# Attention outputs transposed by DMA instead of TensorE, the gate applied in place one unit later, value slices 66 columns wide

## What was changed

The four TensorE transposes of a unit are replaced by one DMA transpose, issued by SyncE from `otm` (now two buffers) straight into `m2`. The gate is then applied in place in `m2`, after the next unit's softmax work. The value matmuls read and write 66 columns rather than 96, and a bank of `pv` is released by the division rather than by the gate. The order of items on TensorE, VectorE and SyncE is rewritten to fit, and the halves of the loads and stores are issued apart, between the transposes.

```diff
         def pe_pv(pe, n, u):
...
-            reader["pv"] = [("v_bm", (n, u))]
+            reader["pv"] = [("v_otm", (n, u))]
...
-                        ins = pe.matmul(pv[:, o:o + 96], lhsT=P[:, u % 2, k:k + 128],
-                                        rhs=vx[:, base + kb, g * 66:g * 66 + 96], start=(kb == 0), stop=(kb == 1))
+                        ins = pe.matmul(pv[:, o:o + 66], lhsT=P[:, u % 2, k:k + 128],
+                                        rhs=vx[:, base + kb, g * 66:g * 66 + 66], start=(kb == 0), stop=(kb == 1))
...
-        def pe_tr(pe, n, u):
-            pe.wait_ge("v_otm", (n, u))
-            pe.wait_ge("g_const", "ident")
-            for c in range(4):
-                ins = pe.transpose(out=tv[:, c // 2, (c % 2) * 128:(c % 2 + 1) * 128], in_=otm[:, c * 128:(c + 1) * 128],
-                                   identity=identb[:])
-            ins.then_inc("p_t", (n, u))
...
         def pe_b(pe):
...
                 if n > 0:
-                    pe_out(pe, n - 1, 0)
-                    pe_out(pe, n - 1, 1)
+                    for c in range(3):
+                        pe_out(pe, n - 1, c)
                 pe_scores(pe, n, 1)
...
-                for u in range(1, 8):
...
+                for u in range(8):
+                    if n > 0 and u < 3:
+                        pe_out(pe, n - 1, (3, 4, 6)[u])
...
                     if u >= 4 and n < 15:
                         pe_q(pe, n + 1, 2 * u - 7)
+                    if u < 6:
+                        pe_scores(pe, n, u + 2)
+                    if n > 0 and u in (1, 2):
+                        pe_out(pe, n - 1, 3 + 2 * u)
                     if 3 <= u < 7 and n < 15:
                         pe_q(pe, n + 1, 2 * u - 6)
...
+                    if u < 7:
+                        pe_pv(pe, n, u + 1)
...
-                    pe_tr(pe, n, u)
...
         def dve_post(dve, n, u):
...
-            if pn >= 0:
-                dve.wait_ge("p_t", (pn, pu))
+            if (n, u) >= (0, 2):
+                before = (n, u - 2) if u > 1 else (n - 1, u + 6)
+                dve.wait_ge("d_tr%d" % (u % 2), before)
...
         def dve_bm(dve, n, u):
-            blk, g = u // 2, u % 2
-            dve.wait_ge("p_t", (n, u))
-            dve.wait_ge("a_bz", (n, 4 * g + 3))
-            if n > 1:
-                dve.wait_ge("p_bo", (n - 2, 7))
...
+            dve.wait_ge("d_tr%d" % (u % 2), (n, u))
+            dve.wait_ge("a_bz", (n, 4 * (u % 2) + 3))
+            m = quarter(m2, n, u)
+            dve.tensor_tensor(out=m, in0=m, in1=quarter(z2, n, u), op=ALU.mult).then_inc("v_bm", (n, u))
...
         def vector_b(dve):
...
                     dve_post(dve, n, u)
                     if u < 7:
                         dve_pT(dve, n, u + 1)
-                    if u not in (0, 7):
-                        dve_bm(dve, n, u)
+                    if u > 0:
+                        dve_bm(dve, n, u - 1)
...
+        def sp_tr(sp, n, u):
+
+            sp.wait_ge("v_otm", (n, u))
+            if n > 1:
+                sp.wait_ge("p_bo", (n - 2, 7))
+            sp.dma_start_transpose(out=quarter(m2, n, u), in_=otm[:, u % 2, :]).then_inc("d_tr%d" % (u % 2), (n, u), 16)
+
         def sync_b(sp):
...
             for n in range(16):
                 sp_r(sp, 2 * n)
                 if n == 0:
                     sp_r(sp, 1)
+                sp_tr(sp, n, 0)
                 if 0 < n <= 8:
                     sp_q(sp, 2 * (n - 1))
+                for u in (1, 2):
+                    sp_tr(sp, n, u)
+                if 0 < n <= 8:
                     sp_q(sp, 2 * (n - 1) + 1)
                     sp_r(sp, 2 * n + 1)
+                for u in (3, 4, 5):
+                    sp_tr(sp, n, u)
                 if n < 14:
-                    sp_n(sp, n + 2)
+                    sp_n(sp, n + 2, 0)
+                sp_tr(sp, n, 6)
                 if n > 8:
                     sp_q(sp, 2 * (n - 1))
+                sp_tr(sp, n, 7)
+                if n < 14:
+                    sp_n(sp, n + 2, 1)
+                if n > 8:
                     sp_q(sp, 2 * (n - 1) + 1)
                     sp_r(sp, 2 * n + 1)
```

More of the change, by code:

```diff
@@ L72, in matmul, with dma_start_transpose @@
         return Issued(self, self.eng and self.eng.matmul(*a, **k))
-    def transpose(self, *a, **k):
-        return Issued(self, self.eng and self.eng.transpose(*a, **k))
+    def dma_start_transpose(self, *a, **k):
+        return Issued(self, self.eng and self.eng.dma_start_transpose(*a, **k))
     def activation(self, *a, **k):
@@ L105, in reciprocal @@
         return Issued(self, self.eng and self.eng.reciprocal(*a, **k))
-EVENTS = ("p_mg p_stat p_u p_z p_o p_b p_s p_pv p_t p_bo p_q p_bz p_k p_v "
+EVENTS = ("p_mg p_stat p_u p_z p_o p_b p_s p_pv p_bo p_q p_bz p_k p_v "
           "a_c a_sq a_rs a_mg a_u a_z a_E a_sink a_exp a_q a_bz a_hk a_k "
           "v_mac v_mod v_gs v_sh v_ad v_h v_uh v_pool v_p v_m v_res v_b v_nk v_k v_vx v_pT v_den v_otm "
-          "v_bm v_y v_ident v_asw "
+          "v_bm v_y v_asw "
           "g_const d_init d_cr0 d_cr1 d_x00 d_x01 d_x10 d_x11 d_s00 d_s01 d_s10 d_s11 d_w0 d_w1 d_w2 d_w3 d_w4 d_w5 d_w6 d_w7 d_g0 d_g1 "
           "d_t0 d_t1 d_a0 d_a1 d_b0 d_b1 d_b2 d_b3 d_z0 d_z1 d_z2 d_z3 d_o0 d_o1 d_o2 d_o3 d_o4 d_o5 d_o6 d_o7 "
-          "d_c0 d_c1 d_c2 d_c3 d_n0 d_n1 d_r0 d_r1 d_r2 d_q0 d_q1 d_q2 d_bq d_bz d_bo d_kv d_eb d_xk").split()
+          "d_c0 d_c1 d_c2 d_c3 d_n0 d_n1 d_r0 d_r1 d_r2 d_q0 d_q1 d_q2 d_bq d_bz d_bo d_kv d_eb d_xk d_tr0 d_tr1").split()
 def width(n):
@@ L208, in build_nc @@
         ones = sb("ones", [128, 128], BF16)
-        identb = sb("identb", [128, 128], BF16)
         vecs_sb = sb("vecs_sb", [128, 80], F32)
@@ L251, in build_nc @@
         kd = sb("kd", [128, 2, 33, 128], BF16, sc)
-        vx = sb("vx", [128, 33, 164], BF16, sc)
+        vx = sb("vx", [128, 33, 132], BF16, sc)
         wk2 = sb("wk2", [128, 2048], BF16, sc)
-        sb("gap", [128, 238], F32, sc)
+        otm = sb("otm", [128, 2, 512], BF16, sc)
+        sb("gap", [128, 254], F32, sc)
         wo2 = sb("wo2", [128, 8192], BF16, sc)
@@ L261, in build_nc @@
         rsf = sb("rsf", [128, 512], F32, sc)
-        otm = sb("otm", [128, 512], BF16, sc)
         xn = xb[:, 0, :]
@@ L874, in gpsimd_a @@
         def gpsimd_a(pool):
[L875 to L878, removed]
             pool.memset(ones[:], 1.0).then_inc("g_const", "ones")
@@ L986, in sync_a @@
                 if n == 16:
-                    sp_n(sp, 0)
+                    sp_n(sp, 0, 0)
+                    sp_n(sp, 0, 1)
         def bl(n):
@@ L1053, in pe_pv @@
                         k = ((kb * 2 + par) * 4 + c) * 128
-                        ins = pe.matmul(pv[:, o:o + 96], lhsT=P[:, u % 2, k:k + 128],
-                                        rhs=vx[:, base + kb, g * 66:g * 66 + 96], start=(kb == 0), stop=(kb == 1))
+                        ins = pe.matmul(pv[:, o:o + 66], lhsT=P[:, u % 2, k:k + 128],
+                                        rhs=vx[:, base + kb, g * 66:g * 66 + 66], start=(kb == 0), stop=(kb == 1))
             ins.then_inc("p_pv", (n, u))
-        tv = pv[:, :].bitcast(BF16).rearrange("p (h r) -> p h r", h=2)[:, :, 768:1024]
-        def pe_tr(pe, n, u):
-            pe.wait_ge("v_otm", (n, u))
-            pe.wait_ge("g_const", "ident")
-            for c in range(4):
-                ins = pe.transpose(out=tv[:, c // 2, (c % 2) * 128:(c % 2 + 1) * 128], in_=otm[:, c * 128:(c + 1) * 128],
-                                   identity=identb[:])
-            ins.then_inc("p_t", (n, u))
         def pe_out(pe, n, c, k0=0, k1=8):
@@ L1169, in pe_b @@
                 if n > 0:
-                    pe_out(pe, n - 1, 0)
-                    pe_out(pe, n - 1, 1)
+                    for c in range(3):
+                        pe_out(pe, n - 1, c)
                 pe_scores(pe, n, 1)
-                if n > 0:
-                    pe_out(pe, n - 1, 2)
                 pe_pv(pe, n, 0)
[L1176 to L1181, removed]
-                for u in range(1, 8):
-                    if 2 <= u < 7:
-                        pe_scores(pe, n, u + 1)
+                for u in range(8):
+                    if n > 0 and u < 3:
+                        pe_out(pe, n - 1, (3, 4, 6)[u])
                     if u == 4 and n == 7:
                         pe_bbias(pe, 3, 0)
-                    if 2 <= u < 4 and n > 0:
-                        pe_out(pe, n - 1, 2 * u + 1)
                     if u >= 4 and n < 15:
                         pe_q(pe, n + 1, 2 * u - 7)
[L1191 to L1195, removed]
+                    if u < 6:
+                        pe_scores(pe, n, u + 2)
+                    if n > 0 and u in (1, 2):
+                        pe_out(pe, n - 1, 3 + 2 * u)
                     if 3 <= u < 7 and n < 15:
@@ L1199, in pe_b @@
                         pe_bbias(pe, 3, 1)
+                    if u < 7:
+                        pe_pv(pe, n, u + 1)
+                    if u == 5 and n > 8:
```

(55 more changed lines are left out.)

## What the kernel has to compute

```python
def swa_sink_mixer(h, kb, vb, pos_bias, mask, w_in, sinks, w_out):
    q, z = jnp.split(h @ w_in, 2, axis=-1)
    ...
    def block_fn(args):
        qn, kn, vn, mn = args
        s = jnp.einsum('bqhgd,bkhd->bhgqk', qn, kn).astype(jnp.float32) + pos_bias
        s = jnp.where(mn[None, None, None], s, NEG_INF)
        m = jnp.maximum(jnp.max(s, axis=-1, keepdims=True), sink)
        p = jnp.exp(s - m)
        p = p / (jnp.sum(p, axis=-1, keepdims=True) + jnp.exp(sink - m))
        return jnp.einsum('bhgqk,bkhd->bqhgd', p.astype(vn.dtype), vn)

    o = lax.map(block_fn, (qb, kb, vb, mask))
    o = o.transpose(1, 0, 2, 3, 4, 5).reshape(B, S, B_WIDTH)
    return (o * jax.nn.silu(z)) @ w_out
```

## The kernel as it stood

| | |
|---|---|
| measured time, median of 3 (range) | 2606.91 us (2606.11 to 2607.41) |
| profiled execution, span of the slowest core | 2607.1 us |
| spans of the 8 cores | 2587.5 to 2607.1 us |
| TensorE matmul busy | 2403.9 us (92%) |
| VectorE busy | 1623.1 us (62%) |
| ScalarE busy | 1171.5 us (45%) |
| hardware DMA queue, share of 16 engines | 25.6% |
| chain that ended last | PE 60%, DVE 18%, issue 10%, DMA 7% |

### Its profile

The page is one execution under the profiler, slowest core; times in us unless marked ns, Lnnn a source line. Parts: engine busy times, 40 slices in busy tenths (PEclk is TensorE's granted clock), DMA queues, the critical chain, the costliest instruction groups (busy, mean ns, idle before and its releaser), DMA issues.

```text
span 2607.1 us, 41862 instructions; the slowest of 8 cores (2587.5 to 2607.1 us)
## 1 busy us (share of the span) xinstructions
PE 2403.9 (92%) x13997; PEld 1153.8 (44%) x14246; DVE 1623.1 (62%) x3398; ACT 1171.5 (45%) x1577; POOL 46.4 (2%) x86
## 2 busy tenths in 40 slices
PE   3999999999999999999999997999999999999995
PEld 1554444444445444444444443444444444444442
DVE  3848557665543757766786643666666556666665
ACT  3434223432252523432244335666666556666652
POOL 0100000000000000000000010000000000000000
PEclk7999999999999999999999998999999999999997
DMA  9856436453034534553453241222222531332212
GB/s 239 148 145 138 122 95 124 114 129 89 29 136 154 109 129 104 145 140 127 110 141 115 98 166 69 98 98 98 98 103 101 202 130 55 121 117 98 98 66 81
DMA packets 50928, 304.99 MB, mean 117 GB/s; under 512 B 6496, under 2 KB 6496, under 8 KB 27488
## 3 DMA queue, kind: packets, MB, share of 16 engines
q1 hardware_dynamic: 41616, 232.56, 25.6%
q0 software_dynamic: 9104, 69.74, 13.9%
HBM read 276.32 MB, written 95.68 MB: 143 GB/s over the span
## 4 chain that ended last, share of the span: by engine, by line
PE 60%; DVE 18%; issue 10%; DMA 7%; ACT 4%; SPq 1%; DVEq 1%; ACTq 0%; POOLq 0%
PE pb L72 40%; PE pq L72 16%; DMA stg<-adaT 4%; DVE xb L102 3%; DVE sS L99 3%; DVE hb L102 2%; PE pv L72 2%; DVE stg L102 2%; DVE P L93 2%; DMA wz<-adaT 1%; ACT L78 1%; DMA xs_d<-xb 1%; ACT P L78 1%; PE ps L72 1%; DVE m L93 1%
## 5 line engine op out<-in xcount | busy, mean ns | idle before, releaser
L72 PE MATMUL pb<-hb,wu 128*128 128x512 bf16 (+2 forms) x2264 | 478.4, 366 | 33.0 <-DVE hb L102 24.9
L72 PE MATMUL pb<-hb,wz 128*128 128x512 bf16 (+2 forms) x2259 | 467.6, 362 | 5.1 <-DVE bias_sb L90 2.0
L72 PE MATMUL pb<-mb,wo 128*128 128x512 bf16 (+1 forms) x2136 | 454.1, 370 | 2.4 <-DVE mb L93 0.3
L78 ACT ACTIVATE zb<-pb,bias_sb 128x512 bf16<-128x512 f32 (+2 forms) x288 | 178.5, 654 | 581.5 <-PE pb L72 526.6
L78 ACT ACTIVATE P<-ps 128x1024 bf16<-128x1024 f32 x256 | 252.9, 1022 | 246.2 <-PE ps L72 246.0
L72 PEld LDWEIGHTS pb<-hb,wu 128*128 128x128 bf16 x2304 | 220.8, 99 | 281.9 <-issue 45.5
L72 PEld LDWEIGHTS pb<-hb,wz 128*128 128x128 bf16 x2304 | 216.8, 98 | 243.8 <-issue 3.8
L78 ACT ACTIVATE ub<-pb,asw 128x512 f32<-128x512 f32 (+2 forms) x288 | 187.6, 656 | 289.3 <-PE pb L72 254.2
L72 PEld LDWEIGHTS pb<-mb,wo 128*128 128x128 bf16 x2176 | 209.0, 98 | 245.3 <-issue 6.8
L99 DVE TENSOR_TENSOR_SCAN sS<-ub,cs 128x512 f32<-128x512 f32 x192 | 246.3, 1283 | 16.5 <-ACT ub L78 12.0
L72 PE MATMUL pq<-m,wo 128*128 128x512 bf16 x982 | 236.7, 383 | 21.3 <-DVE xb L102 10.7
(11 more groups left out here) (115 smaller groups left out, 1948.7 us busy)
## 6 DMA issues: line engine op xcount, KB each, us to landing
xb<-xs_d SPq DMA_DIRECT2D x70, 1024.0 KB, 6.9
stg<-adaT SPq DMA_DIRECT2D x96, 512.0 KB, 4.2
xs_d<-xb SPq DMA_DIRECT2D x43, 1024.0 KB, 4.8
xb<-xf SPq DMA_DIRECT2D x16, 1024.0 KB, 7.5
y<-xb SPq DMA_DIRECT2D x11, 1024.0 KB, 4.2
stg<-xs_d SPq DMA_DIRECT2D x10, 1024.0 KB, 6.9
wz<-adaT SPq DMA_DIRECT2D x16, 512.0 KB, 23.9
xs_d<-stg SPq DMA_DIRECT2D x5, 1024.0 KB, 4.8
```

Source lines behind the costliest of these rows:

```text
L72: return Issued(self, self.eng and self.eng.matmul(*a, **k))
L78: return Issued(self, self.eng and self.eng.activation(*a, **k))
```

## On the chip

New time over old: 1.0075, so slower.

The changed kernel takes 2635.09 us (median), against 2608.18 us for the kernel before in the same comparison. The ratio is 1.0075, with a 95% interval of 1.005 to 1.01: about 20 us slower, where 74 us faster was forecast. The profiled execution took 2631.35 us.

The account below looks back on a forecast made before the run. The prediction took TensorE to bound the attention stage: 2607 us, less 94 us for transposes, the wait ahead of them and narrower value matmuls, plus 20 us for late DMA transposes, gives 2533 us, range 2505 to 2640 us.

Parts of the forecast that it names:

- TensorE bounds the attention stage: Attention stage: TensorE's long matmuls hardly wait, 12.9 us before 612 out-projection and 4.8 us before 1248 value matmuls.
- The wait of 0.32 us a unit ahead of the transposes goes: TensorE before the division's transposes: this wait disappears, 41 us over 128 units, as TensorE needs the block only next item.
- The transposes hold TensorE for 0.31 us a unit, 40 us: TensorE, each unit: removing its transposes saves 0.31 us, 40 us over 128 units.
- The narrower value product gains 0.1 us a unit: Sixteen value matmuls of a unit, 66 instead of 96 columns: up to 0.2 us less, half credited, 13 us.
- Transposes behind 1 MB loads cost 1 us an item, 16 us: SyncE's queue: transposes land perhaps 5 to 10 us after the division, VectorE stands at the gate; 16 us added.
- The strongest way to a slower kernel: DMA transpose longer than a unit of about 6 us; at 7.5 us, about 2750 us; chance of slower overall 0.19.
- Four us at the end, where nothing hides the last transpose: End of the stage: the last DMA transpose is exposed and adds 4 us.

## Looking back

### Why the prediction was wrong

The forecast was 2533 us, 74 us faster; the kernel became about 20 us slower (ratio 1.0075, 1.005 to 1.01). An item has eight units, one value product (the matmuls of the weighted exponentials with the values) each. The main cause: TensorE does not set the pace everywhere in an item. In units 0 to 3 VectorE's program is nearly full (busy 20.13 of 21.28 us), and TensorE waits for it before value products 1 and 4. Much of what the change took off TensorE there became a longer wait, and the new order moved a group of the q projection out of unit 3, where it had cost nothing. The wait in unit 3 grew from 1.46 to 2.66 us, and a stretch at half clock (1.2 instead of 2.4 GHz) often followed. With the q groups put back one place the changed kernel fell from 1.0075 to 0.9927 of the kernel before; with 2.6 us less of VectorE work an item it fell to 0.9919; with both, to 0.9816.

- **TensorE bounds the attention stage: the step that failed.** It was read from small waits summed over ten items. In unit 3 the kernel before stood 1.46 us already, and from one value product to the next it took 6.68 us against 5.02 us in unit 4. The saving differs accordingly: unit 4 went from 5.02 to 4.57 us at full clock, and unit 3, with 1.75 us of matmuls moved out of it besides, only from 6.68 to 6.31 us.
- **The wait of 0.32 us a unit ahead of the transposes goes, because nothing on TensorE needs the transposed block soon: wrong.** TensorE waited for the division, and the next value product still does: it needs the buffer that the division frees, and the multiplication by the bias, which stands behind the division in VectorE's program. Without transposes the wait moved to that product: 38.7 us before the transposes and 8.5 us before the value products became 85.9 us before the value products. Putting the multiplication ahead of the division did not help (ratio 1.0142), as both must be done before the product in either order.
- **The transposes hold TensorE for 0.31 us a unit, 40 us: the size is right, the credit was not.** Together with the narrower product, unit 1 is 0.45 us shorter, unit 2 0.77 us, and unit 4 and the second layer's unit 5 0.45 us at full clock. The rest of the item gave more than that back: per item of the second layer, as means over all cores, unit 4 took 0.95 us more than before (with its half-clock stretches), unit 6 1.48 us, and the stretch with the z projections 1.49 us, of which some 1.4 us is the q group that was moved there, less the transposes.
- **The narrower value product gains 0.1 us a unit: a little low.** Up to the start of the next projection group its sixteen matmuls take 0.49 us (2304.49 to 2304.98) instead of 0.68 us; with that group counted in, 2.31 us instead of 2.44 us. So it is 0.13 to 0.19 us.
- **A new order costs nothing: a step that was passed over.** The forecast priced what was removed and never walked through the new order. One q group fewer between value products 3 and 4 left TensorE with nothing to do for 2.66 us. In the second layer TensorE and ScalarE also took a q group and the norm's statistics in opposite order, so TensorE stood 1.51 us for a bank in unit 6 (5.19 us before, 6.67 us after, 5.01 us with the q groups put back).
- **Transposes behind 1 MB loads cost 1 us an item, 16 us: the mechanism was there, and 5 to 9 us of it reached the time.** They landed in 2.4 us as a rule and in 13.3 us at worst, and VectorE waited 64.3 us for them in all. With the gate not waiting for them the kernel gained only about 5 us by the ratio (1.0075 to 1.0056), which the measurement does not resolve, and the stage 9 us (978 to 970 us, median of the cores). They reach TensorE in the first layer, where unit 5 took 5.97 us with them and 4.58 us without. The strongest way to a slower kernel was named as a slow DMA transpose; that was the wrong one.
- **Four us at the end, where nothing hides the last transpose: about right.** The last out projection waited 7.7 us for the gate, 2.4 us before, so 5.3 us more.
- **The later second half of a load was not forecast.** It is issued behind the last transpose. In the second layer ScalarE stands at it and then comes late to read the z projections out of PSUM, so TensorE waits for them, 12.9 us in all against 1.6 us before. No run put this load back. Timeline of ScalarE in the changed kernel:

```profile
2288.35 0.69 ACT L78 ACTIVATE z<-pq,bias_sb 128x512 bf16<-128x512 f32 x1
2291.68 1.06 ACT L78 ACTIVATE xsq<-xb 128x1024 bf16<-128x1024 f32 x1 [2.63 <-DMA xb<-xs_d]
```

- **The clock was taken as constant.** It fell to 0.96 over 900 us from 1.00; as an estimate, 4% of 900 us is up to 36 us of full-speed work on the slowest core. After the 2.66 us wait, unit 4 took over 4.7 us in 81 of 104 cases (13 items, 8 cores) and 5.93 us on average; with the wait cut to 0.29 us it took 4.57 us in all 104. So the wait cost more than its length, by 1.36 us an item or about 19 us. In one such unit the granted clock was 0.62, after 1.00 up to the wait, and eight matmuls took 3.13 us instead of 1.89 us. The Trainium skill, "TensorE: Matmul & The Clock Gate", Part 1, says the clock gate's default is throttled and that activity releases it; the 0.62 behind a wait agrees with that. How much of the loss is the clock's alone was not isolated: the edits that shortened the wait shortened the half-clock stretches with it.

### What to carry to other kernels

Before crediting time removed from the busiest engine, divide the loop into its units and ask of each which engine sets its length; a mean of small waits hides a unit that another engine already bounds. There, a wait does not vanish with the instruction that showed it, it moves to the next one that needs the same engine. A unit with such a wait is the place for filler work, and taking filler out of it can cost three times: in the wait, in the clock behind it, and where the filler goes. When work of one engine is reordered, the engines that read its results have to be reordered with it. And a cause that looks small beside a larger one should be measured again once the larger one is gone: here unit 5 of the first layer went from 5.97 to 7.48 us when the waits ahead of it were taken away.

### What the hardware showed that was not expected

Taken by itself the DMA transpose was cheap. Of the tile m in the changed kernel (L75 is now the DMA transpose):

```profile
L75 SPq DMA_TRANSPOSE m<-otm x128: 1173/1177/3672, 1602.8 to 2591.6; - x128
L93 DVE TENSOR_TENSOR m<-m,z x128: 415/418/427, 1607.8 to 2595.4; 128x512 bf16<-128x512 bf16 x128
...
DMA to landing us min/median/max: 2.4/2.4/13.3
```

SyncE is held 1.18 us to issue one (median), 128 KB land in 2.4 us (median; 13.3 us at most, among loads of 1 MB), and the DMA share of the stage goes from 0.28 to 0.40. The gate, now with all operands in SBUF, takes 418 ns; with the transposed block in PSUM it took 420 ns (groups by form of the kernel before, 1960 to 2560 us):

```profile
L93 DVE TENSOR_TENSOR m<-pv,z 128x512 bf16<-128x512 bf16 x77 | 32.3, 420 | 4.5 <-PE pv L75 4.5
```

The Trainium skill, "VectorE: DVE Perf Modes", section "The perf-mode tier table (the rule you actually need)", puts a tensor_tensor with any operand in PSUM one tier below bf16 in SBUF. The measurement here decides otherwise: with one of its two bf16 operands in PSUM the gate was as fast as with both in SBUF.
